# ScalarE takes the squared relu of four FFN steps in the PSUM bank, and half of one norm's evictions

**Trace summary.** One profiled execution on the slowest core, in us unless ns is written; L12 is line 12 of the kernel. 1 busy time (PEld: TensorE's weight loads), 2 busy tenths in 40 slices (PEclk: granted clock), 3 DMA queues, 4 the chain that ended last, 5 costly groups with the idle time before them and its releaser, 6 DMA issues.

```text
span 985.1 us, 18477 instructions; the slowest of 8 cores (982.1 to 985.1 us)
## 1 busy us (share of the span) xinstructions
PE 930.5 (94%) x5056; PEld 408.7 (41%) x5056; DVE 688.3 (70%) x1049; ACT 557.2 (57%) x765; POOL 29.4 (3%) x56
## 2 busy tenths in 40 slices
PE   1489999999999999999999999999999999999998
PEld 1234444444444434343434344444444444444443
DVE  1157959767857898987777788986645566665557
ACT  4068899999898988888888851362121111111110
POOL 4000000000000000000000000000000000000000
PEclk9699999999999999999999999999999999999999
DMA  9998202200732153255555558258155052300013
GB/s 184 168 207 179 86 2 44 45 1 1 151 72 58 55 163 68 39 87 86 86 86 84 89 129 257 75 99 136 37 86 86 1 86 35 52 1 2 32 72 153
DMA packets 28318, 83.22 MB, mean 84 GB/s; under 512 B 14400, under 2 KB 14528, under 8 KB 22592
## 3 DMA queue, kind: packets, MB, share of 16 engines
q0 software_dynamic: 7488, 50.33, 30.5%
q1 hardware_dynamic: 20736, 31.71, 10.6%
HBM read 118.73 MB, written 8.39 MB: 129 GB/s over the span
## 4 chain that ended last, share of the span: by engine, by line
PE 89%; DMA 4%; issue 2%; DVE 2%; ACT 1%; POOL 0%; another core or an unknown queue 0%; DVEq 0%; ACTq 0%; SPq 0%; POOLq 0%
PE ps L1122 23%; PE ps L1110 22%; PE ps L1045 8%; PE ps L1089 6%; PE ps L1139 6%; PE ps L1015 5%; PE ps L1133 5%; PE ps L1170 4%; DMA arena<-w_in 4%; PE ps L1153 4%; PE ps L1032 3%; PE ps L1174 1%; PE ps L996 1%; PE ps L1022 1%; DMA arena<-x 1%
## 5 line engine op out<-in xcount | busy, mean ns | idle before, releaser
L1122 PE MATMUL ps<-arena 128*128 128x512 bf16 x1024 | 228.7, 379 | 1.2 <-DVE arena L1479 1.2
L1110 PE MATMUL ps<-arena 128*128 128x512 bf16 x1024 | 228.9, 379 | 0.3 <-issue 0.3
L1506 DVE TENSOR_TENSOR arena<-arena 128x1024 bf16<-128x1024 f32 (+3 forms) x160 | 169.5, 1061 | 47.7 <-ACT arena L1299 46.6
L1272 ACT ACTIVATE arena<-ps 128x512 f32<-128x512 f32 x96 | 56.9, 596 | 234.5 <-PE ps L1110 173.8
L1284 ACT ACTIVATE arena<-ps 128x1024 f32<-128x1024 f32 (+3 forms) x160 | 143.4, 896 | 33.2 <-PE ps L1174 21.8
L1292 ACT ACTIVATE arena<-arena 128x1024 bf16<-128x1024 f32 (+3 forms) x160 | 148.9, 931 | 9.6
L1479 DVE TENSOR_TENSOR arena<-arena 128x512 bf16<-128x512 f32 x128 | 88.3, 692 | 93.6 <-ACT arena L1272 90.0
L1299 ACT ACTIVATE arena<-ps 128x1024 f32<-128x1024 f32 (+3 forms) x160 | 142.3, 890 | 18.1 <-PE ps L1139 17.4
L1122 PEld LDWEIGHTS ps<-arena 128*128 128x128 bf16 x1024 | 98.5, 98 | 122.0 <-issue 6.4
L1110 PEld LDWEIGHTS ps<-arena 128*128 128x128 bf16 x1024 | 98.4, 98 | 117.3 <-issue 3.1
L1486 DVE TENSOR_TENSOR arena<-ps,arena 128x512 f32<-128x512 f32 x128 | 88.5, 691 | 37.5 <-PE ps L1122 35.0
(11 more groups left out here) (93 smaller groups left out, 624.6 us busy)
## 6 DMA issues: line engine op xcount, KB each, us to landing
arena<-w_ff POOLq DMA_DIRECT2D x28, 1024.0 KB, 16.0
arena<-w_ada POOLq DMA_DIRECT2D x12, 1024.0 KB, 11.7
arena<-x SPq DMA_DIRECT2D x16, 512.0 KB, 7.2
out<-arena SPq DMA_DIRECT2D x15, 512.0 KB, 2.6
arena<-x SPq DMA_DIRECT2D x3, 2048.0 KB, 19.5
arena<-w_in POOLq DMA_DIRECT2D x4, 1024.0 KB, 59.8
arena<-w_out SPq DMA_DIRECT2D x8, 512.0 KB, 4.7
arena<-w_in POOLq DMA_DIRECT2D x4, 512.0 KB, 31.1
```

The lines of the kernel that those rows point to most:

```text
L1110: last = pe.matmul(bank(BANK[g]), lhsT=ring[base + h][:, kc % 4, ffc * 128:(ffc + 1) * 128], rhs=h2T[t][:, kc, :], start=kc == 0, stop=kc ...
L1122: last = pe.matmul(bank(BANK[g]), lhsT=gT[s % 2][:, ffc, tbi * 128:(tbi + 1) * 128], rhs=ring[base + 2 + h][:, ffc % 4, fh * 512:(fh + 1) ...
L1506: dve.tensor_tensor(out=a_v[n % NA][:, :, qlo:512], in0=u_v[n % 4][:, :, qlo:512], in1=r_v[n % 2][:, :, qlo:512], op=ALU.mult).then_inc(v_ ...
```

**Starting point.**

| | before |
|---|---|
| device time, median of 2 runs | 986.64 us (986.60 to 986.68) |
| profiled execution, its own time | 986.61 us |
| its span, slowest core | 985.1 us (cores 982.1 to 985.1) |
| TensorE busy | 930.5 us, 94% |
| VectorE busy | 688.3 us, 70% |
| ScalarE busy | 557.2 us, 57% |
| GpSimd busy | 29.4 us, 3% |
| chain that ended last | TensorE 89%, DMA 4%, issue 2%, VectorE 2%, ScalarE 1% |
| mean granted TensorE clock, by core | 0.987 to 0.993 |

**Computes.**

```python
h = modulate(rms_norm(x, norm1_g), shift1, scale1)
b_gate, c_gate, u, q, k, v = jnp.split(h @ w_in, IN_SPLITS, axis=-1)   # w_in 1024 x 3072
y_conv = b_gate * causal_depthwise_conv(c_gate * u, conv_w)            # 3 taps, 512 channels
q, k = rms_norm(q, q_norm_g), rms_norm(k, k_norm_g)                    # 8 heads of 64
# stick-breaking attention: a = sigmoid(z) * prod of (1 - sigmoid(z)) of later keys, causal
y_attn = stick_breaking_attention(q, k, v)
mix = concat([rms_norm(y_conv, conv_out_g), rms_norm(y_attn, attn_out_g)])
x = x + gate1 * (mix @ w_out)
h2 = modulate(rms_norm(x, norm2_g), shift2, scale2)
f = jnp.square(jax.nn.relu(h2 @ w_ff1)) @ w_ff2                        # 1024 -> 4096 -> 1024
x = x + gate2 * f
```

**Patch.** For the FFN steps s = 0 to 3, those beside attention, ScalarE takes F1's whole eviction. It writes relu back into the PSUM bank, then squares from the bank into `gT` as bfloat16. Before, VectorE took the maximum with 0 into an SBUF scratch tile and multiplied that by itself. In the second norm of tile 0, the even four of eight evictions (N) go from VectorE to ScalarE. The scheduler has new durations for some operations, keeps the attention operations of one kind in the order of their units, and so gives new orders on all three engines. The diff also prepares attention units with two key blocks (`PAIRED`), and is rewritten to count blocks as well as units, but that set is empty here: slots, buffers and lags come out as they were.

```diff
+PAIRED = set()
...
     if k == "N":
-        return task[1] > 0 and task[2] % 2 == 0
+        return task[2] % 2 == 0
...
+ON_ACT = ()
+F1A = (0, 1, 2, 3, 4, 5, 6, 7)
...
+def eng(x):
...
+    if k == "F1":
+        return "A" if x[1] < 4 and x[2] in F1A else "D"
+    return "A" if k in ON_ACT else "D"
...
-        return {"X": 0.97, "XR": 0.49, "T": 0.68, "Q": 0.5, "QB": 0.575, "QE": 0.535, "RS": 0.5, "NS": 0.97, "NR": 0.5, "N": 0.68, "F1": 0.5}[k]
+        return {"V": 0.5, "VY": 0.5, "VS": 0.5, "C": 0.5, "X": 0.97, "XR": 0.49, "T": 0.68, "Q": 0.5, "QB": 0.575, "QE": 0.535, "RS": 0.5, "NS": 0.97, "NR": 0.5, "CT": 0.6, "N": 0.68 - 0.1 * (k == "N" and t[1] == 0), "F1": 0.5 if k == "F1" and t[1] > 3 else 1.05, "NN": 0.95, "XN": 0.95}[k]
...
     if k == "C":
-        return (0.6, 0.68, 1.2)[t[3]]
+        return (0.6, 0.63, 1.0)[t[3]]
...
     if k == "F1":
-        return 0.61 if on_act(t) else 1.41
+        return 0.61 if on_act(t) else 1.31
...
                 if on_act(g):
-                    op("A", g, ("P", x), ("D", f1[n - 2]), ("M", ("out", 0)), ("A", f1[n - 1]) if on_act(f1[n - 1]) else None)
-                op("D", g, ("A", g) if on_act(g) else ("P", x), ("P", ("F2", s - 2, 3, 1, 1)) if s >= 2 else None, ("D", f1[n - 1]) if n else None)
+                    op("A", g, ("P", x), (eng(f1[n - 2]), f1[n - 2]), ("M", ("out", 0)), ("A", f1[n - 1]) if on_act(f1[n - 1]) else None)
+                op(eng(g), g, ("A", g) if on_act(g) else ("P", x), ("P", ("F2", s - 2, 3, 1, 1)) if s >= 2 else None)
...
-        cs = [(max(t0, ready[o]), o) for o in open_[e]]
+        cs = [(max(t0, ready[o]), o) for o in open_[e] if o[1][0] not in ("AL", "AR", "AU", "VA") or o[1][1] == 0 or (e, (o[1][0], o[1][1] - 1)) in fin]
...
-                if t:
-                    pe.wait_ge(a_ev, max(AEV[("N", t, kc)] for kc in range(4 * h, 4 * h + 4, 2)))
+                pe.wait_ge(a_ev, max(AEV[("N", t, kc)] for kc in range(4 * h, 4 * h + 4, 2)))
...
-                    if t == 3:
-                        act.wait_ge(v_a, NU)
+                    if t == 0:
+                        act.wait_ge(p_fill, last_of(("Q", "V", "C"), (3,)))
...
-            if k == "F1":
+            if k == "F1" and eng(task) == "A":
+                s, ffc = task[1:3]
+                e = AEV[task]
+                if s >= 2:
+                    act.wait_ge(p_fill, FILL[("F2", s - 2, 3, 1)])
+                if s == 0:
+                    act.wait_ge(p_fill, max(FILL[("A", 10)], FILL[("A", 11)]))
+                act.wait_ge(p_fill, FILL[task])
+                act.activation(out=bank(BANK[task]), in_=bank(BANK[task]), func=AF.Relu).then_inc(a_ev, 1)
+                act.wait_ge(a_ev, e - 1)
+                act.activation(out=gT[s % 2][:, ffc, :], in_=bank(BANK[task]), func=AF.Square).then_inc(a_ev, 1)
+            elif k == "F1":
```

More of the change, by code:

```diff
@@ L32, with first_of, last_of_row, diag @@
 NTT = 4
+PAIRED = set()
 UNITS = []
+BLOCKS = []
 for _i in range(NTT):
     for _c in range(4):
-        for _kb in range(4 * _i + 3, -1, -1):
-            UNITS.append((_i, _c, _kb))
-NU = len(UNITS)
-COMPS = [sum(1 for u in UNITS[:n] if u[2] > 0) for n in range(NU + 1)]
-LASTU = [n for n, u in enumerate(UNITS) if u[2] == 0]
-def qlo_of(n):
-    i, c, kb = UNITS[n]
-    return max(0, kb - 4 * i) * 128
+        for _t in range(_i, -1, -1):
+            for _k in (1, 0) if (_i, _c, _t) in PAIRED else (3, 2, 1, 0):
+                _g = 2 if (_i, _c, _t) in PAIRED else 1
+                BLOCKS += [(len(UNITS), _b) for _b in range(_g)]
+                UNITS.append((_i, _c, _g, (4 if _g == 1 else 2) * _t + _k))
+NU = len(UNITS)
+NB = len(BLOCKS)
+def first_of(n):
+    i, c, g, k = UNITS[n]
+    return g == 1 and k == 4 * i + 3
+def last_of_row(n):
+    return n == NU - 1 or first_of(n + 1)
+B0 = [BLOCKS.index((n, 0)) for n in range(NU)]
+Z2 = B0[next(n for n, u in enumerate(UNITS) if u[:2] == (3, 0))]
+Z30 = B0[next(n for n, u in enumerate(UNITS) if u[:2] == (3, 1))]
+COMPS = [sum(1 for m in range(n) if not last_of_row(m)) for n in range(NU + 1)]
+PAIRS = [sum(1 for u in UNITS[:n] if u[2] == 2) for n in range(NU + 1)]
+LASTU = [n for n in range(NU) if last_of_row(n)]
+def qlo_of(n):
+    i, c, g, k = UNITS[n]
+    return max(0, k - 4 * i) * 128 if g == 1 else 0
+def diag(n):
+    i, c, g, k = UNITS[n]
+    return g == 1 and k >= 4 * i
+def tile_of(n):
+    i, c, g, k = UNITS[n]
+    return k // 4 if g == 1 else k // 2
+def slots(items, allowed):
+    slot, prev, last = {}, {}, {}
+    for n, x in enumerate(items):
+        s = min(allowed(x), key=lambda k: last.get(k, (-1, None))[0])
+        slot[x] = s
+        prev[x] = last[s][1] if s in last else None
+        last[s] = (n, x)
+    return slot, prev
+NUB = 4
+NUB2 = 4
+NR = 2
+NR2 = 2
+NS = 3
+NA = 3
+NA2 = 3
+LAG = 4
+LAG2 = 4
+WIDE = (3, 1)
+u_slots = lambda m: range(NUB2 if UNITS[BLOCKS[m][0]][:2] >= WIDE else NUB)
+r_slots = lambda n: range(NR2 if UNITS[n][:2] >= WIDE else NR)
+a_slots = lambda m: range(NA2 if UNITS[BLOCKS[m][0]][:2] >= WIDE else NA)
+U_AT, U_PREV = slots(range(NB), u_slots)
+R_AT, R_PREV = slots(range(NU), r_slots)
+A_SLOT, A_PREV = slots(range(NB), a_slots)
 FSTEPS = [(0, 0), (1, 0), (2, 0), (3, 0)] + [(q, t) for q in (3, 0, 1, 2) for t in (1, 2, 3)]
@@ L67, in on_act @@
     return False
+ON_ACT = ()
+F1A = (0, 1, 2, 3, 4, 5, 6, 7)
+def eng(x):
+    k = x[0]
+    if k == "C":
+        return "A" if x[3] == 0 and "C" in ON_ACT else "D"
+    if k == "X":
+        return "A" if x[1] == 0 or "X" in ON_ACT else "D"
+    if k == "NS":
+        return "A" if x[1] or "NS" in ON_ACT else "D"
+    if k == "F1":
+        return "A" if x[1] < 4 and x[2] in F1A else "D"
+    return "A" if k in ON_ACT else "D"
 def apart(task):
@@ L124, in modes @@
         return "ff"
-    n = t[1]
-    first = "v" if avs_of(n) else "s"
-    if n >= NU:
+    m = t[1]
+    first = "v" if avs_of(m) else "s"
+    if m >= NB:
         return first + "v"
-    return first + ("f" if UNITS[n][2] >= 4 * UNITS[n][0] and not MASK else "s")
+    return first + ("f" if diag(BLOCKS[m][0]) else "s")
 def took(e, t):
@@ L138, in took @@
             n = t[1]
-            return 2 * w(n) + (2 * w(n - 1) if n and UNITS[n - 1][2] > 0 else 0)
+            return 2 * w(n) + (2 * w(n - 1) if n and not last_of_row(n - 1) else 0)
         if k == "PB":
-            n = t[1]
-            s = sum(w(u) for u in avs_of(n))
-            if n < NU:
+            m = t[1]
+            s = sum(w(BLOCKS[x][0]) for x in avs_of(m))
+            if m < NB:
+                n = BLOCKS[m][0]
                 s += w(n) + (SWITCH["v", "s"] if s else 0)
-                if UNITS[n][2] >= 4 * UNITS[n][0] and not MASK:
+                if diag(n):
                     s += 0.11 + SWITCH["s", "f"]
@@ L186, with pb_of, avs_of @@
 ALIAS = False
[L189 to L201, removed]
+def pb_of(m):
+    return m // 2 * 2 + (LAG2 if UNITS[BLOCKS[m // 2 * 2][0]][:2] >= WIDE else LAG)
+AVS = {}
+for _m in range(NB):
+    AVS.setdefault(pb_of(_m), []).append(_m)
+def avs_of(m):
+    return AVS.get(m, [])
+PB_END = pb_of(NB - 1) + 1
 def held_for(t):
@@ L304, in plan @@
             t, tbi, fh, p = x[1:]
-            op("P", x, *[("D", ("W", kc)) for kc in range(8)], ("D", ("C", t, 3, 2)) if p == 0 else ("D", ("VY", 4 * t + 3)), ("M", ("x1", t)), ("A", ("RS", t)))
+            op("P", x, *[("D", ("W", kc)) for kc in range(8)], ("D", ("C", t, 3, 2)) if p == 0 else (eng(("VY",)), ("VY", 4 * t + 3)), ("M", ("x1", t)), ("A", ("RS", t)))
             op("D", x, ("P", x))
@@ L332, in plan @@
             if h == 0:
-                op("P", x, ("M", ("w2", s if s < 4 else -1, FSTEPS[s][0])), *[("D", ("F1", s, f)) for f in range(8)])
+                op("P", x, ("M", ("w2", s if s < 4 else -1, FSTEPS[s][0])), *[(eng(("F1", s, f)), ("F1", s, f)) for f in range(8)])
             else:
@@ L355, in plan @@
         op("D", ("W", kc), ("M", ("wo", kc)), ("D", ("A", 4)), ("D", ("A", 5)), *tile_ops(3, ("Q",)))
-    for n, (i, c, kb) in enumerate(UNITS):
-        op("P", ("PA", n), ("A", ("AL", n)), ("A", ("AR", n - 1)) if n else None, ("P", ("PA", n - 1)) if n else None)
[L358 to L368, removed]
+    for m, (n, b) in enumerate(BLOCKS):
+        i, c = UNITS[n][:2]
+        op("P", ("PB", m), ("A", ("AU", m - 1)) if m else None, ("D", ("QB", i, c)), ("D", ("QB", i, 4 + c)), ("P", ("PB", m - 1)) if m else None)
+        op("A", ("AU", m), ("P", ("PB", m)), ("D", ("VA", U_PREV[m])) if U_PREV[m] is not None else ("P", ("O", 0, 3, 1, 1)) if U_AT[m] >= NUB else None)
+        op("D", ("VA", m), ("A", ("AR", n)), ("P", ("PB", pb_of(A_PREV[m]))) if A_PREV[m] is not None else ("M", ("vs", 0)) if A_SLOT[m] >= NA else None)
@@ new lines, in plan @@
+    for n, (i, c, g, kb) in enumerate(UNITS):
+        m = B0[n]
+        r = R_PREV[n]
+        old = ("D", ("VA", B0[r] + UNITS[r][2] - 1)) if r is not None else None
+        if g == 2:
+            op("D", ("VX", n), ("A", ("AU", m)), ("A", ("AU", m + 1)))
```

(69 more changed lines are left out.)

139 lines of the change are left out of this document (81 added, 58 removed).

**Predicted.** The prediction took TensorE to set the end, with attention's later end on a full ScalarE costing nothing. Winning 2 of 5.5 us of TensorE's idle time gave 986.6 - 2 = 984.6 us, range 979 to 990.5.

**After the run.** Run time went up by 0.84%.

| | before | changed |
|---|---|---|
| device time, median | 986.59 us (8 runs) | 995.05 us (9 runs) |
| ratio, 95% interval | | 1.0084 (1.0073 to 1.0095) |
| profiled execution's span, slowest core | 985.1 us | 995.0 us |
| spans of the cores | 982.1 to 985.1 us | 990.4 to 995.0 us |
| TensorE / VectorE / ScalarE busy | 930.5 / 688.3 / 557.2 us | 935.1 / 645.4 / 589.5 us |

The kernel became 8.5 us slower; the prediction was 984.6 us, range 979 to 990.5. One of the nine runs of the changed kernel, 1063.16 us, was in a disturbed state of one die and is left out of the ratio.

The account below looks back on a forecast made before the run.

Parts of the forecast that it names:

- What bounds the kernel: Beside attention and after: TensorE sets the end; the move can only bring back its gaps in 400 to 600 us.
- The price of the passes: FFN's first product, 32 groups: about 38 us more on ScalarE, 44 less on VectorE; four norm evictions move, 2 us.
- When attention ends: 425 to 575 us: ScalarE's load would be 156 us in 150, so attention ends at 588 us instead of 578.
- That costs TensorE nothing while it has other work.: Attention's later end: the first tile's third and fourth FFN slices, at present done behind attention, fill the 10 us.
- The gain of 2 us from VectorE: 350 to 600 us: less loaded VectorE answers attention's multiplications sooner, winning 2 of TensorE's 5.5 us idle time.
- The way to slower: First product's banks wait behind attention's ScalarE passes, three filler banks run dry: 4 to 8 us gaps, 992 us; no own chance.
- Some us either way: Orders elsewhere in the kernel are replanned, which can shift the time by some us either way.

**Why the prediction was wrong.**

**The main cause.** ScalarE had no room for the squared relus beside attention. Its longer work made TensorE wait at the ends of the FFN steps, 6.2 us in all, and moved attention's end from 583.3 to 610.6 us. With the changed kernel's very instructions, orders and waits, but with ScalarE's two passes over 64 columns instead of 512 (217 and 223 ns instead of 606 and 598; the other columns are left out), the kernel took 0.9994 of the time before (0.9984 to 1.0005), where the change itself took 1.0084. The move of the relus alone, with the old durations and the old norm, took 1.0083 (1.0063 to 1.0103), so the other parts of the change aren't needed for the loss. Of the two effects it is the waits that cost time: with the short passes attention still ended at 599.5 us, 16 us later than before, and nothing was lost. Whether the waits come from ScalarE's full queue or from the length of the last two passes alone, no run separates.

**What bounds the kernel.** The prediction said that TensorE's stream sets the end, and that only its gaps can be won or lost. That held: between 424 and 700 us TensorE's shown waits rose from 1.6 to 7.2 us, which is 5.6 of the 7.4 us that the kernel lost between 420 us and the end of tile 3's output product.

**The price of the passes.** It said 38 us more on ScalarE, and 44 us less on VectorE for the relus and 2 us less for the norm. The passes measured 19.4 + 19.1 = 38.5 us, and VectorE's busy time fell by 42.9 us: near enough. ScalarE's busy time rose by only 32.3 us; the records of passes that follow each other at once overlap (one square starts at 538.46 us and takes 0.60, and the next pass starts at 538.96). The norm's four passes were given no price on ScalarE; they took 0.81 us each there instead of 0.54. The Trainium skill's page "ScalarE: Activation LUTs", section "Rules for kernel authors", budgets about 0.3 us for an activation whose bias is a pointer operand, which these passes' source doesn't give, and 0.83 ns for an element. The trace agrees in the slope, (606 - 217) / 448 = 0.87 ns and (598 - 223) / 448 = 0.84 ns, and leaves about 0.17 us for the fixed part of these passes.

**When attention ends.** It said 10 us later, from 23 of the 32 groups in 425 to 575 us and the idle time left there, and put the end before the change at 578 us, where attention's last product came at 583.3. It was 27 us later. The term was mis-sized twice. First, a later end of attention draws the remaining groups in as well: all 32 were done before it. Second, ScalarE's idle time is no store to be drawn on, since it is spread between passes that wait for TensorE. While step 1's first product ran, ScalarE did 16 instead of 25 instructions of attention. While the first products of steps 0, 1 and 2 ran it did 6, 9 and 11 fewer, 26 passes of about 0.95 us, or 25 us, in stretches that were 6.5 us shorter in all. While the second products of these steps ran, in which ScalarE could have caught up, it did about as many as before (24, 28 and 27 instead of 25, 26 and 26): it was busy for 79 to 87% of them, and its own waits there were all for TensorE's attention products.

**"That costs TensorE nothing while it has other work."** This is the step that failed. It held for attention's late end as such: with the short passes that end was 16 us late at no cost. It failed for the hand-overs on the way, which the sum put at nothing. The other work was counted in microseconds, and not asked for at each moment. It was also less than was said: the third slice's second product ended at 576.0 us, ahead of attention's last product at 583.3, so only the fourth slice lay behind attention, and not quite all of it. At the end of a first product the second one needs all eight squared relus, and attention needs its AR pass. Both now stand in the queue of one full engine. At the end of the third step's first product, at 540 us, four ScalarE passes lie in a row on the critical path, 3.2 us, in which TensorE twice had nothing ready: 1.3 us ahead of attention's product and 0.9 ahead of F2. The wait ahead of attention's product came at the ends of three first products (steps 1, 2 and 3, 4.0 us in all), that ahead of F2, the second product, at three as well (steps 0, 2 and 3, 2.2 us). Before, F2 waited for another engine, VectorE, while attention's work ran on from ScalarE, and the waits for it were 1.2 us in all. In step 3, the last one, ten half products of tile 1's output product had covered the wait; their data is loaded once attention's last score product is done, now at 601.6 instead of 573.6 us. With the planner told the longer duration of the relus (1.27 instead of 1.05 us), TensorE had only attention's last products between 606.7 us and that output product's start at 612.7, 3.7 us of it idle, and the kernel took 1.0125 (1.0108 to 1.0142).

**The gain of 2 us from VectorE.** It didn't come. Of the 5.5 us of TensorE's idle time that it drew on, 1.6 lay in 350 to 400 us and 2.35 in 400 to 425, nearly all of it ahead of the moved squared relus, whose first product starts at 419 us. And VectorE was not what attention waited for: TensorE waited 0.8 us for attention's multiplications in either kernel, and VectorE's idle time ahead of attention's multiplications rose from 47.7 to 112.6 us, nearly all of it waiting for ScalarE's AR.

**The way to slower.** The prediction's rival had the size (4 to 8 us of new gaps, 992 us), but the wrong carrier, the filler banks held by two passes. With the bank released after the first pass the kernel took 1.0099 (1.0082 to 1.0115), no better, and in the changed kernel TensorE's waits ahead of the first products were 0.2 us in all beside attention. Such a time, 992 us, also lay outside the range that was given.

**The new orders.** "Some us either way" was right as a size and was left without a price. With the relus back on VectorE, the new durations, the norm's split and the new rule of order took 1.0075 (1.0060 to 1.0090), by another mechanism: the planned order no longer had those ten half products ahead of step 3's second product, and TensorE waited for VectorE's last squares, 1.9 us in step 3 and 2.4 in step 4. With them put back by rule the kernel took 1.0014 (1.0004 to 1.0024). The two losses don't add. Both are waits of a second product for its squares: with short ScalarE passes the changed kernel has its ten half products behind the second product too, and loses nothing, as TensorE doesn't wait for its last squares there. With the relus on VectorE, and each of the other parts put into the plan alone, only the convolution's durations take the ten half products away, and of these the third (1.0 instead of 1.2 us). The kernel with the convolution's durations alone ran slower than the one before, but its times were too scattered for a size.

**What to carry to other kernels.**

Before moving work to an engine beside the bottleneck, ask what the bottleneck waits for at each hand-over, not only whether the engine's average has room: busy for 82% beside the first products and for 86% from 425 to 575 us, in a loop with the bottleneck, ScalarE had none to give. Here two producers of the same consumer did better on different engines, where the work of one went on while the other was waited for; it is worth a try elsewhere. A scheduler's small change of an assumed duration can take away the filler behind a hand-over; look for where that filler went before explaining the time by the engine that was moved.

**What the runs showed of the hardware.**

- On 128x512 float32, ScalarE's relu and square, both from PSUM, took 606 and 598 ns. VectorE's maximum from PSUM took 688 ns and its square from SBUF 693. So the slower engine for this work was VectorE, and the change still lost. For the norm's eviction of 128x512 bfloat16 from PSUM it was the other way round: 0.54 us on VectorE, 0.81 on ScalarE.
- On core 7 the granted clock fell to 0.5, the 1.2 GHz level, twice for 3.4 us, at 543.5 and 594.7 us, right behind two of the new gaps of TensorE (a mean of 0.93 over 525 to 550 and over 575 to 600 us). From 420 us on the other cores had one such fall or none, and their spans grew by 7 to 11 us all the same. So the falls can be why core 7 was the slowest, but not the loss.
